# Turning q and k in place, a later normalisation, and y ahead of a weight half

**Trace summary.** The page is one execution under the profiler, slowest core; times in us unless marked ns, Lnnn a source line. Parts: engine busy times, 40 slices in busy tenths (PEclk is TensorE's granted clock), DMA queues, the critical chain, the costliest instruction groups (busy, mean ns, idle before and its releaser), DMA issues.

```text
span 722.6 us, 12665 instructions; the slowest of 8 cores (701.6 to 722.6 us)
## 1 busy us (share of the span) xinstructions
PE 665.4 (92%) x5024; PEld 539.8 (75%) x5024; DVE 505.2 (70%) x581; ACT 461.5 (64%) x584; POOL 200.6 (28%) x212
## 2 busy tenths in 40 slices
PE   3798899889999999699999999999999999898883
PEld 2587899779999998587896689669867886554441
DVE  3584864696567678858567757866776777788777
ACT  5663983678555965567546746785577567766661
POOL 0193015510183008900660037104700570000000
PEclk9988999999999999999998989998999899999997
DMA  8989999989688786999789978998989898999993
GB/s 238 288 235 286 269 293 257 330 251 310 212 251 295 209 305 195 273 254 321 243 271 294 261 277 275 303 272 271 295 280 291 264 307 272 288 309 308 321 324 78
DMA packets 60482, 196.50 MB, mean 272 GB/s; under 512 B 13008, under 2 KB 13008, under 8 KB 60064
## 3 DMA queue, kind: packets, MB, share of 16 engines
q1 hardware_dynamic: 59256, 190.54, 86.1%
q0 software_dynamic: 1168, 5.16, 2.8%
HBM read 193.28 MB, written 2.39 MB: 271 GB/s over the span
## 4 chain that ended last, share of the span: by engine, by line
PE 53%; DMA 20%; DVE 8%; POOL 8%; ACT 4%; issue 3%; SPq 2%; DVEq 0%; POOLq 0%; ACTq 0%
DMA ring<-in_w_items 20%; PE acc L554 17%; PE acc L559 10%; PE acc L556 6%; DVE wl L390 6%; PE acc L590 4%; PE acc L591 4%; PE acc L592 4%; ACT wh L755 3%; PE score L698 3%; POOL stc L475 2%; POOL rot L473 2%; POOL rot L474 2%; POOL kT L481 2%; POOL qT L481 1%
## 5 line engine op out<-in xcount | busy, mean ns | idle before, releaser
L390 DVE TENSOR_TENSOR wl<-ring,wh 128x1024 bf16<-128x1024 f32 x336 | 423.4, 1287 | 169.8 <-ACT wh L755 167.7
L755 ACT ACTIVATE wh<-ring 128x1024 fp32r<-128x1024 f32 x336 | 345.0, 1052 | 111.8 <-DMA ring<-in_w_items 99.4
L554 PE MATMUL acc<-xhl,wh 128*128 128x144 f32 (+3 forms) x1664 | 320.4, 306 | 25.9 <-DVE wl L390 24.1
L554 PEld LDWEIGHTS acc<-xhl,wh 128*128 128x128 f32 x1664 | 241.1, 195 | 38.4 <-DVE wl L390 19.0
L559 PE MATMUL acc<-xb,wl 128*128 128x72 bf16 (+3 forms) x1664 | 152.1, 236 | 0.0
L473 POOL TENSOR_TENSOR rot<-st,sin 64x72 f32<-64x72 f32 (+2 forms) x48 | 41.6, 867 | 320.0 <-ACT st L774 291.4
L556 PE MATMUL acc<-xhl,wh 128*128 128x392 f32 (+1 forms) x384 | 122.4, 331 | 0.0
L559 PEld LDWEIGHTS acc<-xb,wl 128*128 128x128 bf16 x1664 | 95.4, 100 | 25.6 <-issue 6.0
L556 PEld LDWEIGHTS acc<-xhl,wh 128*128 128x128 f32 x384 | 74.8, 195 | 0.1
L590 PE MATMUL acc<-wh,xhl 128*72 128x512 f32 x128 | 72.9, 570 | 0.0
L591 PE MATMUL acc<-wh,xhl 128*72 128x512 f32 x128 | 50.9, 398 | 0.0
(11 more groups left out here) (133 smaller groups left out, 552.2 us busy)
## 6 DMA issues: line engine op xcount, KB each, us to landing
ring<-in_w_items SPq DMA_DIRECT2D x336, 512.0 KB, 6.8
cK<-in_cache_k SPq DMA_DIRECT2D x8, 448.0 KB, 7.1
cV<-in_cache_v SPq DMA_DIRECT2D x8, 448.0 KB, 8.4
xw<-in_x_t SPq DMA_DIRECT2D x8, 424.0 KB, 11.1
gates<-in_bias_gates POOLq DMA_DIRECT2D x2, 576.0 KB, 10.5
out_k<-kT SPq DMA_DIRECT2D x24, 36.0 KB, 5.7
out_v<-vT SPq DMA_DIRECT2D x24, 36.0 KB, 4.7
wst<-in_w_st POOLq DMA_DIRECT2D x1, 864.0 KB, 10.0
```

The costliest lines, as they stand in the source:

```text
L390: return nc.vector.tensor_tensor(out, src, hi.bitcast(F32), ALU.subtract)
L554: mm(out, wh[:, slot, kk], upper(k), start=k == 0, stop=False)
L755: go(wh[:, s % HALVES], ring[:, n % RING, half], ACT.Copy).then_inc(w_round, 1)
```

**Starting point.**

| | before |
|---|---|
| median of 3 runs | 720.91 us (718.04 to 767.75) |
| the profiled execution's own time | 724.36 us |
| its span on the slowest core (core 5) | 722.6 us |
| spans of the eight cores | 701.6 to 722.6 us |
| TensorE busy | 665.4 us, 92% |
| VectorE / ScalarE / GpSimd busy | 505.2 / 461.5 / 200.6 us |
| HBM read and written | 193.28 and 2.39 MB, 271 GB/s |
| bias of one gate, issue to landing (576 KB) | 10.5 us |
| share of the chain that ended last | PE 53%, DMA 20%, DVE 8%, POOL 8%, ACT 4% |

**Computes.**

```python
def rope(x, pos):
    ...
    x1, x2 = xf[..., :half], xf[..., half:]
    return jnp.concatenate([x1 * cos - x2 * sin, x2 * cos + x1 * sin], axis=-1).astype(x.dtype)

def gmlp_branch(u, v, z, ln_g, ln_b, w_s, b_s):
    ...
    u = jax.nn.gelu(u, approximate=False)
    v = layer_norm(jax.nn.gelu(v, approximate=False), ln_g, ln_b)
    ...
    mixed = jnp.einsum('gij,bcjgd->bcigd', w_c, vr) + jnp.swapaxes(b_s[:, :rows], 0, 1)[:, :, None]
    ...
    return u * mixed * jax.nn.silu(z), v

def mix_and_norm(x, y_a, o_b, z_b, g_a, g_b, w_o_a, w_o_b, w_out, ln_g, ln_b):
    y_b = o_b.reshape(o_b.shape[:2] + (ATTN_WIDTH,)).astype(x.dtype) * jax.nn.silu(z_b)
    merged = jax.nn.sigmoid(g_a) * (y_a @ w_o_a) + jax.nn.sigmoid(g_b) * (y_b @ w_o_b)
    return layer_norm(DN_ALPHA * x + merged @ w_out, ln_g, ln_b)
```

**Change tried.** Staging buffers `st` and `stc` go; ScalarE puts q and k straight into `qT` and `kT`, and GpSimd turns them there. What GpSimd waited for before its last operation, ScalarE now waits for before it puts. The three normalisation steps move from items 53, 57 and 57 to items 64, 66 and 68, and with the last of them the loads that follow on GpSimd. At item 142, y of the attention branch is rounded and split before, not after, the first half of the weight item three ahead. The sigmoid of the last gates comes two items later.

```diff
-AT_NORM = (AT_SQRT, AT_SQRT + 4, AT_SQRT + 4)
+AT_NORM = tuple(range(3 * FRAME + 10, 3 * FRAME + 16, 2))
...
-          (item_no("gate", 1, 1, 3) + 2, "gate", 1, 0, 2), (item_no("gate", 1, 3, 3) + 2, "gate", 1, 2, 4)]
+          (item_no("gate", 1, 1, 3) + 2, "gate", 1, 0, 2), (item_no("gate", 1, 3, 3) + 4, "gate", 1, 2, 4)]
...
-        st, rot, stc = sb("st", 2, KEY_N[0]), sb("rot", KEY_N[0]), sb("stc", KEY_N[0])
+        rot = sb("rot", KEY_N[0])
...
-            if kind in "qk":
-                c0, c1 = cols_of(kind, g)
-                return st[:, QK.index(n) % 2, 0:c1 - c0]
-            return {"v": vT[:, KEY_AT[g]:KEY_AT[g] + KEY_N[g]], "zb": yb[:, h % 8], ...
+            if kind == "q":
+                return qT[:, g]
+            return {"k": kT[:, KEY_AT[g]:KEY_AT[g] + KEY_N[g]], "v": vT[:, KEY_AT[g]:KEY_AT[g] + KEY_N[g]], ...
...
-                part_turned(g_.tensor_tensor(rot[top, 0:size], src[bottom], sin[bottom, cols], ALU.mult))
-                part_turned(g_.tensor_tensor(rot[bottom, 0:size], src[top], sin[top, cols], ALU.mult))
-                part_turned(g_.tensor_tensor(stc[:, 0:size], src, cos[:, cols], ALU.mult))
-                if h > 0:
-                    pool.wait_ge(scored, h)
-                    pool.wait_ge(k_stored, 16 * GROUPS * h)
-                out = qT[:, g] if kind == "q" else kT[:, KEY_AT[g]:KEY_AT[g] + size]
-                g_.tensor_tensor(out, stc[:, 0:size], rot[:, 0:size], ALU.add).then_inc(roped, 1)
+                part_turned(g_.tensor_tensor(rot[top, 0:size], own[bottom], sin[bottom, cols], ALU.mult))
+                part_turned(g_.tensor_tensor(rot[bottom, 0:size], own[top], sin[top, cols], ALU.mult))
+                part_turned(g_.tensor_tensor(own, own, cos[:, cols], ALU.mult))
+                g_.tensor_tensor(own, own, rot[:, 0:size], ALU.add).then_inc(roped, 1)
...
-                if n == 3 * FRAME + 7:
+                if n == AT_NORM[-1] + 1:
                     values_normal()
...
-                if kind in "qk" and (i := QK.index(n)) >= 2:
-                    act.wait_ge(roped, i - 1)
+                if kind in "qk" and h > 0:
+                    act.wait_ge(scored, h)
+                    act.wait_ge(k_stored, 16 * GROUPS * h)
...
+                    if half == 0 and n == AT_YB:
+                        round_y(1)
                     if (m := ahead(n)) is not None:
                         round_half(m, half)
-                    if half == 0 and n == AT_YB:
-                        round_y(1)
...
+                    if half == 0 and n == AT_YB:
+                        split_y(1)
                     if (m := ahead(n)) is not None:
                         split_half(m, half)
-                    if half == 0 and n == AT_YB:
-                        split_y(1)
```

More of the change, by code:

```diff
@@ L381, in place_of @@
             kind, g, h, _ = ITEMS[n]
-            if kind in "qk":
-                c0, c1 = cols_of(kind, g)
-                return st[:, QK.index(n) % 2, 0:c1 - c0]
-            return {"v": vT[:, KEY_AT[g]:KEY_AT[g] + KEY_N[g]], "zb": yb[:, h % 8], "za": za[:, h % 8], "u": ya[:, h % 8],
+            if kind == "q":
+                return qT[:, g]
+            return {"k": kT[:, KEY_AT[g]:KEY_AT[g] + KEY_N[g]], "v": vT[:, KEY_AT[g]:KEY_AT[g] + KEY_N[g]], "zb": yb[:, h % 8], "za": za[:, h % 8], "u": ya[:, h % 8],
                     "va": vaT[:, h % 2]}[kind]
@@ L466, in turn_by_position @@
                 top, bottom = slice(0, P // 2), slice(P // 2, P)
-                src = st[:, i % 2, 0:size]
+                own = place_of(n)
                 pool.wait_ge(*put_of(n))
```

**Estimate beforehand.** The prediction took TensorE to bound the kernel where the change acts. From 720.9 us it took 4.5 (normalisation), 2 (y) and 1 (smoother rounding), and added 1 (gate bias): about 714.5 us, range 707 to 721 us.

**Outcome.** Change in run time: -0.96%.

The changed kernel takes 714.41 us (median of 20 runs, 710.61 to 723.38) against 721.36 us (20 runs) for the kernel before, run beside it. The ratio is 0.9904, with a 95% interval from 0.988 to 0.9929: 1.0% faster, or 6.9 us, by the interval 5 to 9 us. The profiled execution took 712.18 us; its slowest core is core 7.

The account below looks back on a forecast made before the run.

Parts of the forecast that it names:

- The later normalisation: In head 3, TensorE's 4.7 us wait for qT ahead of the scores should go: 4 to 5 us back.
- Turning in place: ScalarE's 28.9 us of waits for the turned kT should go, priced near zero as TensorE was mostly busy.
- y ahead of a weight half: At TensorE's 3.0 us wait for y1hl, about 2 us should come back, the weight half behind being later.
- smoother rounding: No place named; some 1 us may come back.
- The later fetch of the gate bias: Bias fetched after the moved normalisation, needed by VectorE about 14 us on: charged 1 us.
- a slower kernel of about 736 us: VectorE stalls some 6 us at the gate sum, late weight splits stop TensorE, clock falls; slower by over 2%: 0.04.

**Why the prediction came out right, and which of its terms did not.**

The main cause: the gMLP normalisation of head 3 no longer runs on VectorE while GpSimd turns that head's q and k. Moved alone, it makes the kernel 0.57% faster (interval 0.22 to 0.92%), 4.1 us of 724.27 us; the whole change is 0.96% faster (0.71 to 1.2%). On the slowest core of the kernel before, VectorE ran from 285.8 to 298.6 us without a gap: four normalisation operations, with weight splits ahead of them and behind. A GpSimd operation on a k, 0.47 us when nothing hinders it, took 6.02 us beside it, and TensorE then waited 4.7 us (4.7 to 5.8 us by core) for the last turned q ahead of the scores. In the changed kernel no core waits over 0.3 us there, and from the first turning to the scores of that head the cores take 31.8 us and not 37.7 us. With 5.3 us of spare VectorE work put into the same stretch the wait was back, at 0.6 to 5.3 us by core, and the kernel 1.1% slower than with the same work elsewhere. The clock is no rival: with the normalisation moved alone, the granted clock averaged 0.977 in both kernels.

VectorE's run delays GpSimd in two ways, and no run here separates them. One is the hold. The other is VectorE's own part in a q: it adds the upper part of the sum before GpSimd can start, in program order behind the same run. The add for the fifth of the six q and k items, and GpSimd's first operation on it, in the kernel before and then in the changed one:

```profile
296.10 0.21 DVE L931 TENSOR_TENSOR st<-acc,st 128x72 f32<-128x72 f32 x1
299.06 0.34 POOL L473 TENSOR_TENSOR rot<-st,sin 64x72 f32<-64x72 f32 x1
```

```profile
295.81 0.22 DVE L926 TENSOR_TENSOR qT<-acc,qT 128x72 f32<-128x72 f32 x1
296.11 0.33 POOL L472 TENSOR_TENSOR rot<-qT,sin 64x72 f32<-64x72 f32 x1 [1.94 <-DVE qT L926]
```

Counted from the head's first turning, the add ends at 22.9 us before and at 19.3 us after the change, and GpSimd starts at 25.7 and 19.3 us (medians of eight cores). So without the hold GpSimd could have started this q at most 2.8 us sooner, an estimate from these times; for the other 3.6 us of the 6.4 us it needed the earlier add. With y ahead of the weight half alone, one core had no such hold in head 3: there GpSimd stood idle 4.9 us for this add, and TensorE still waited 4.2 us for qT.

The prediction of 714.5 us lies beside the measured 714.41 us. The normalisation alone, 4.1 us off 721.36 us, would make it about 717 us, so an agreement to 0.1 us is in part luck. Point by point:

- The later normalisation should give back 4 to 5 us, the wait ahead of head 3's scores. Alone it gave 4.1 us (1.6 to 6.7). The wait that was named and the size held. In the changed kernel head 3's scores come 5.9 us sooner, counted from its first turning, and the next head's turning begins 3.4 us sooner. Part of what is taken back was in no term: at the normalisation's new place TensorE waits 1.0 to 1.7 us for a weight half on seven of the eight cores (1.3 to 1.7 us on all eight with the normalisation moved alone), where the kernel before has no such wait. On the slowest core this is

```profile
322.66 1.09 PE L548 MATMUL acc<-xhl,wh 128*128 128x144 f32 x8 [1.65 <-DVE wl L389]
```

  The rest was not isolated.
- Turning in place should be worth about nothing, since TensorE was busy through nearly all of ScalarE's 28.9 us of waits for the staging buffers. That held: alone it measured 1.0015 (0.9984 to 1.0046), and the later normalisation gained its 0.57% with 33.0 us of such waits still there. One thing was not foreseen: alone, the hold fell on a q with three items behind it, 5.9 to 8.3 us long, and TensorE's wait grew to 5.8 to 8.4 us.
- y ahead of a weight half should give 2 us of a 3.0 us wait. This is the step that failed. Alone it measured 1.0011 (0.9971 to 1.0052), 0.8 us slower in the middle, where the bounds run from 2.1 us faster to 3.8 us slower. On the slowest core the wait for y fell from 3.0 to 0.6 us, but 4.4 us of wait for weight halves appeared on the same products, from 0.2 us. The reason given, that the weight half is later by the same work, cancels the term and does not cut it by a third: by core the two waits together are 2.2 to 4.4 us before and 3.8 to 5.4 us with y ahead.
- Another 1 us from smoother rounding was not seen. TensorE's waits for weight halves, over the whole kernel, did not shrink: 22.0 to 32.1 us by core before (median 26.7 us), 27.9 to 33.5 us in the changed kernel (median 30.5 us).
- The later fetch of the gate bias was charged 1 us, with a stall of 6 us on VectorE, late weight splits and a falling clock as the way to a slower kernel of about 736 us. The stall came on every core, 6.8 to 11.2 us of it, and on seven of the eight TensorE did not notice: it was in the next head's wide k, whose weights were already split. The slowest core's window around the stall (us; PE, PEld, DVE, ACT, POOL busy; granted clock; DMA share; GB/s):

```profile
338.10:347.30 9.20, 9.20 (x55) 7.80 (x54) 2.47 (x4) 3.19 (x4) 0.00 (x0) 1.00 1.01 287
```

  TensorE is busy for all 9.20 us. On core 0, with the stall of 11.2 us, it waited 2.4 us for a weight half behind it. The clock did not fall either: from 356 to 440 us it was 0.98 to 1.00 by core, against 0.93 to 1.00 before. So the charge was about zero on all cores but one, and the slower kernel did not come.

The sum is therefore nearer than its terms. The three parts alone measured 4.1 us faster, 1.1 and 0.8 us slower, 2.2 us faster in all against 6.9 us for the whole. Some of the gap is shown: turning in place alone pays 2.3 us more in head 3's front, where the hold is longer (40.0 against 37.7 us), and this goes when the normalisation moves. Some is the width of the intervals, about 2 to 3 us either way for each part. Whether turning in place adds a gain of its own once the normalisation is out of its way stays open: both together measured 0.9875 (0.98 to 0.995), the normalisation alone 0.9943 (0.9908 to 0.9978).

On the hold, the Trainium skill, page "SBUF — State Buffer", section "SBUF: two separate sides", says that VectorE and GpSimd share one pair of SBUF ports as an exclusive lock, which an operation of VectorE with two SBUF inputs takes too against a GpSimd operation that reads SBUF, and that the loser blocks for the whole instruction. The trace agrees in kind: the normalisation steps and the weight splits have two such inputs, and GpSimd's 0.34 and 0.47 us became about 1.2 and 1.3 us opposite one operation. In length it differs: the 6.02 us hold went over six instructions of VectorE.

**What to carry to other kernels.**

Before pricing an engine's wait, look at whether the bounding engine idles with it: 28.9 us of ScalarE's waits were worth nothing that was measured, one wait of 4.7 us on TensorE most of what was gained. Where GpSimd works towards a deadline, keep long runs of VectorE out of that stretch, and look also at VectorE's own tasks that GpSimd needs and that stand behind the run. A stretch where GpSimd is idle is the better place, though not always free: the spare work cost nothing that was measured there, the moved normalisation 1.0 to 1.7 us of TensorE's time on seven cores of eight. Moving one task ahead of another on the same engine is worth only what the second can afford to wait: add up the waits of both before and after.

**What the runs showed of the hardware that was not expected.**

GpSimd was slowed in two ways beside VectorE. Mostly one of its operations took as long as one of VectorE's, so that operations of 0.34 and 0.47 us became a train of 1.1 to 1.3 us steps. Now and then one was held through a whole run: 6.02 us in head 3 of the kernel before, on all eight cores, 5.9 and 8.3 us with in-place turning alone, 4.76 us at 348.72 us in the changed kernel, beside four weight splits in a row. What decides between the two was not tried. VectorE pays as well: a pair of weight splits takes 2.34 us when GpSimd is idle or held, and 2.5 to 2.8 us while GpSimd's operations on 72 or 136 elements come through in between.
